# An autoregressive decoder step with a mixture of experts: the shared expert's down projection computed ahead of the expert loop and stored as the start value of the scatter target

**Trace summary.** How to read it: one execution, slowest core, us unless ns; L and a number is a source line. 1 busy time by engine, 2 the same in 40 slices (tenths; PEclk the granted TensorE clock), 3 DMA queues, 4 the chain that set the end, 5 groups by cost and what they waited for, 6 DMA issues and landing times.

```text
span 1206.8 us, 16595 instructions
## 1 busy us (share of the span) xinstructions
PE 1085.1 (90%) x5866; PEld 536.8 (44%) x5866; DVE 449.7 (37%) x1005; ACT 205.1 (17%) x445; POOL 261.1 (22%) x282
## 2 busy tenths in 40 slices
PE   5999899998999968999999988998899899889992
PEld 3455455556776556543333333333334333333330
DVE  0445775405553367322322322223122213221348
ACT  4311110003342023011111111111111111110110
POOL 1011222002204100222313231322223123313230
PEclk9999999996999989989999999999999999999996
DMA  9789799854655951779999999999999999999955
GB/s 317 275 299 331 250 347 278 248 164 179 226 143 176 357 225 68 300 301 380 370 370 391 383 388 363 391 384 368 367 383 383 364 357 390 384 352 367 337 108 222
DMA packets 80885, 370.73 MB, mean 307 GB/s; under 512 B 12897, under 2 KB 27278, under 8 KB 52647
## 3 DMA queue, kind: packets, MB, share of 16 engines
q1 hardware_dynamic: 47088, 258.50, 53.9%
q0 software_dynamic: 26848, 81.95, 24.9%
q10 hardware_dynamic: 6916, 29.84, 7.0%
HBM read 342.62 MB, written 66.02 MB: 339 GB/s over the span
## 4 chain that ended last, share of the span: by engine, by line
PE 57%; DMA 32%; DVE 6%; issue 2%; SPq 1%; ACT 1%; POOL 0%; ACTq 0%; DVEq 0%; POOLq 0%
DMA mem<-in_w_up_e 31%; PE pb L1480 15%; PE pb L1186 10%; PE pb L1341 4%; PE pb L1500 4%; PE pb L1190 3%; PE pb L1074 3%; PE pb L1101 2%; PE pb L1319 2%; PE pb L1412 2%; PE pb L1260 2%; PE pb L1541 1%; PE pb L1273 1%; SPq L602 1%; DVE mem L1784 1%
## 5 line engine op out<-in xcount | busy, mean ns | idle before, releaser
L1480 PE MATMUL pb<-mem 128*32 128x512 f32 (+2 forms) x1792 | 350.5, 604 | 25.9 <-DMA mem<-in_w_up_e 25.9
L1480 PEld LDWEIGHTS pb<-mem 128*32 128x32 f32 (+2 forms) x1792 | 119.9, 131 | 242.6 <-issue 242.6
L1500 PE MATMUL pb<-mem 128*32 128x512 f32 (+2 forms) x896 | 177.4, 597 | 2.6 <-issue 2.6
L1985 DVE SCALAR_TENSOR_TENSOR mem<-pb,mem 128x256 f32<-128x256 f32 x48 | 32.4, 675 | 321.3 <-ACT mem L1044 250.9
L1074 PE MATMUL pb<-mem 128*128 128x128 f32 (+2 forms) x649 | 97.3, 287 | 59.5 <-ACT mem L1033 26.6
L774 POOL DMA_INDIRECT y_d<-mem x48 | 69.8, 1454 | 301.9 <-DVE mem L1991 159.7
L1186 PE MATMUL pb<-mem 128*128 128x384 f32 x384 | 129.3, 491 | 0.0
L1074 PEld LDWEIGHTS pb<-mem 128*128 128x128 f32 (+2 forms) x649 | 74.3, 148 | 117.2 <-issue 50.9
L1500 PEld LDWEIGHTS pb<-mem 128*32 128x32 f32 (+2 forms) x896 | 56.9, 129 | 97.8 <-issue 97.8
L769 POOL DMA_INDIRECT mem<-h_d,mem x54 | 61.6, 1140 | 165.0 <-issue 135.6
L1186 PEld LDWEIGHTS pb<-mem 128*128 128x128 f32 x384 | 71.4, 191 | 57.1 <-issue 9.7
(11 more groups left out here) (263 smaller groups left out, 972.4 us busy)
## 6 DMA issues: line engine op xcount, KB each, us to landing
mem<-in_w_gate_e SPq DMA_DIRECT2D x64, 1024.0 KB, 15.9
mem<-in_w_up_e SPq DMA_DIRECT2D x64, 1024.0 KB, 24.3
mem<-in_w_down_e SPq DMA_DIRECT2D x64, 1024.0 KB, 22.2
mem<-in_w_ada SPq DMA_DIRECT2D x24, 1024.0 KB, 10.3
mem<-in_w_in SPq DMA_DIRECT2D x8, 1536.0 KB, 13.2
mem<-new_d POOLq DMA_DIRECT2D x16, 512.0 KB, 8.2
out<-in_cache_k_w ACTq DMA_DIRECT2D x8, 1020.0 KB, 7.4
out<-in_cache_v_w ACTq DMA_DIRECT2D x8, 1020.0 KB, 20.8
```

The lines of the kernel that those rows point to most:

```text
L1480: mm = eng.matmul(pb[t % 2][lo:hi, :].rearrange("p (q f) -> p q f", q=2), lhsT=xT[t][:, k, lo:hi], rhs=wgu[c][:, :, k, :], start=(k == 0), ...
L1500: mm = eng.matmul(pb[2 + half][lo:hi, :], lhsT=he[t][:, f, lo:hi], rhs=wdn[c][:, f, 512 * half:512 * half + 512], start=(f == 0), stop=(f ...
L1985: eng.scalar_tensor_tensor(out=hh[t].rearrange("p (k f) -> p f k", k=2), in0=pairs(pb[t % 2][:, FE:2 * FE]), scalar=gcol[t], in1=pairs(sge ...
```

**Old kernel.**

| | us |
|---|---|
| median of 3 runs | 1207.48 |
| lowest and highest | 1206.21, 1208.64 |
| the profiled execution's own time | 1208.64 |
| its span in the profile | 1206.8 |
| TensorE busy | 1085.1 (90%) |
| VectorE busy | 449.7 (37%) |
| ScalarE busy | 205.1 (17%) |
| GpSimd busy | 261.1 (22%) |
| chain that ended last: TensorE, DMA, VectorE | 57%, 32%, 6% |
| DMA over the whole span | 307 GB/s mean |

**Reference program.**

```python
def _moe(h, w_router, b_router, w_gate_e, w_up_e, w_down_e, w_gate_s, w_up_s, w_down_s):
    ...                                   # gates: top 8 of 64, in 4 of 8 groups
    def chunk_fn(args):
        xc, gc = args
        a = jnp.einsum('nd,edf->nef', xc, w_gate_e)
        b = jnp.einsum('nd,edf->nef', xc, w_up_e)
        hc = jax.nn.silu(a) * b * gc[..., None]
        return jnp.einsum('nef,efd->nd', hc, w_down_e)

    routed = lax.map(chunk_fn, (xp, gp)).reshape(-1, D)[:n]
    shared = (jax.nn.silu(xt @ w_gate_s) * (xt @ w_up_s)) @ w_down_s
    return (routed + shared).reshape(B_, T_, D)

    # in _trunk_layer
    x = x + g2 * _moe(h2, w_router, b_router, w_gate_e, w_up_e, w_down_e,
                      w_gate_s, w_up_s, w_down_s)
```

**Change tried.** The ten shared down products move from behind the loop to ahead of it, between the last shared gate and up product and the first transposes of gathered rows. They use four PSUM banks in turn (`YB`) instead of eight. ScalarE copies each product, without the factor `g2`, into one of three row buffers and writes each finished tile to `y_d`, in place of the zeros that were written there; only the 128 dummy rows behind the tokens are still zeroed. The adding scatters therefore add to the shared result, and the ten multiplications and ten additions of VectorE behind the loop are gone: the final `(y + z) * g2 + x` covers the shared part. `w_down_s` is loaded through the third slot of the weight ring behind the output projection's weights. The loads of the fourth expert's gate and up weights, whose buffer overlaps that slot, wait for the ten products. GpSimd, ScalarE and VectorE wait for the writes of the rows before they enter the loop.

```diff
@@ ring_items
-    items += [("wo", 0), ("wo", 1), ("wo", 2), ("sgate", 0), ("sup", 0)]
-    slots += [0, 1, 2, 0, 1]
+    items += [("wo", 0), ("wo", 1), ("wo", 2), ("sgate", 0), ("sup", 0), ("sdown", 0)]
+    slots += [0, 1, 2, 0, 1, 2]
@@ buffers
-        wd = at(m_hT, 2, D)
-        shared_t = [at(m_vr + 512 * i, 512) for i in range(2)]
+        y_row = [at(m_cv + 2 * NTOK + D * i, D) for i in range(2)] + [at(m_vr, D)]
@@ SyncE
+                elif kind == "sdown":
+                    dst = slot[:, 0:2 * D].rearrange("p (k n) -> p k n", k=2)
+                    src = a["w_down_s"].rearrange("z (k p) n -> p (z k) n", p=P)
...
             eng.wait_ge(s_zw, 16)
-            eng.wait_ge(s_sca, 16 * ZW)
+            eng.wait_ge(s_sca, 32)
             eng.wait_ge(s_scb, 16 * ZW)
             load_dn(1, first[1])
             load_dn(2, first[2])
             eng.wait_ge(s_su, 4)
             load_gu(2, first[2])
             load_dn(3, first[3])
+            eng.wait_ge(s_sd_, 2 * TILES)
             load_gu(3, first[3])
...
-            eng.wait_ge(s_gu, 3 * groups)
-            eng.dma_start(wd, a["w_down_s"].rearrange("z (k p) n -> p (z k) n", p=P)).then_inc(s_cst, 16)
             eng.wait_ge(s_all, 1)
@@ GpSimd
-            for to, done in ((y_d, s_sca), (z_d, s_scb)):
-                for r0 in range(0, TR, P):
-                    n = min(P, TR - r0)
-                    eng.dma_start(to[r0:r0 + n, :], zero[0:n, 0:D]).then_inc(done, 16)
+            for half in range(2):
+                eng.dma_start(y_d[NTOK:TR, 512 * half:512 * half + 512], zero[:, 0:512]).then_inc(s_sca, 16)
+            for r0 in range(0, TR, P):
+                n = min(P, TR - r0)
+                eng.dma_start(z_d[r0:r0 + n, :], zero[0:n, 0:D]).then_inc(s_scb, 16)
...
+            for i, tiles in enumerate(YROWS):       # the same two lines on ScalarE and VectorE
+                eng.wait_ge(s_yw[i], 16 * tiles)
             eng.wait_ge(s_meta, 2)
@@ ScalarE, behind the shared Silu
+            for j, tt in enumerate(ORDER):
+                if j >= 3:
+                    eng.wait_ge(s_yw[j % 3], 16)
+                for half in range(2):
+                    u = 2 * j + half
+                    eng.wait_ge(s_sd_, u + 1)
+                    eng.activation(y_row[j % 3][0:nt(tt), 512 * half:512 * half + 512], pb[YB[u % 4]][0:nt(tt), :],
+                                   ACT.Copy).then_inc(s_ysh, 1)
+                eng.wait_ge(s_ysh, 2 * j + 2)
+                eng.dma_start(y_d[tok(tt), :], y_row[j % 3][0:nt(tt), :]).then_inc(s_yw[j % 3], 16)
@@ TensorE, ahead of the first transposes
             shared_rest(1, 1)
+            ring_in(n_d)
+            wd = ring[slots_of[n_d]][:, 0:2 * D].rearrange("p (k n) -> p k n", k=2)
             eng.wait_ge(s_hs, 2)
+
+            def shared_down(u):
+                tt, half = ORDER[u // 2], u % 2
+                if u >= 4:
+                    eng.wait_ge(s_ysh, u - 3)
+                for f in range(2):
+                    mm = eng.matmul(pb[YB[u % 4]][0:nt(tt), :], lhsT=hs[:, f, tok(tt)], rhs=wd[:, f, 512 * half:512 * half + 512],
+                                    start=(f == 0), stop=(f == 1))
+                mm.then_inc(s_sd_, 1)
+
+            for u in range(10):
+                shared_down(u)
...
+            eng.wait_ge(s_ysh, 10)
             eng.wait_ge(s_meta, 2)
@@ TensorE, behind the loop
-            def shared_down(u):
-                ...
-            eng.wait_ge(s_ya, 3 * groups + 1)
-            eng.wait_ge(s_yd, 3 * groups + 1)
-            eng.wait_ge(s_cst, 32)
-            for u in range(2 * TILES):
-                shared_down(u)
@@ VectorE, behind the loop
-            for u in range(2 * TILES):
-                tt, cols = ORDER[u // 2], slice(512 * (u % 2), 512 * (u % 2) + 512)
-                n, s = nt(tt), int(tt == SAMPLE)
-                eng.wait_ge(s_sd_, u + 1)
-                eng.tensor_tensor(shared_t[u % 2][0:n, :], pb[u % 8][0:n, :], g2[s][0:n, cols], ALU.mult).then_inc(s_ysh, 1)
-                eng.wait_ge(s_ysh, u + 1)
-                link(eng.tensor_tensor(x_t[0:n, tt, cols], x_t[0:n, tt, cols], shared_t[u % 2][0:n, :], ALU.add))
```

More of the change, by code:

```diff
@@ L236, in wo_done @@
     return u + 1 + 3 * (u // 5 + 1)
+YB = (0, 1, 2, 3)
+YROWS = (2, 2, 1)
 def ring_items():
@@ L472, in build @@
         s_h2w = [sem(f"s_h2w{i}") for i in range(2)]
+        s_yw = [sem(f"s_yw{i}") for i in range(len(YROWS))]
         s_lg, s_rz, s_sc, s_su, s_sg, s_hs, s_sd_, s_ysh, s_M, s_G, s_gw, s_rT, s_meta = (
@@ L789, in _ @@
             added, also, copied = (eng.alloc_register(n) for n in ("added", "also", "copied"))
-            eng.reg_mov(added, 16 * ZW)
+            eng.reg_mov(added, 32)
             eng.reg_mov(also, 16 * ZW)
@@ L824, in _ @@
                 scatter(z_d, s_scb, 2, *fifth[1:])
-            eng.wait_ge(s_sca, 48 * groups + 16 * ZW)
+            eng.wait_ge(s_sca, 48 * groups + 32)
             eng.wait_ge(s_scb, 32 * groups + 16 * ZW)
@@ L1037, in _ @@
             eng.nop().then_inc(s_ya, 1)
+            for i, tiles in enumerate(YROWS):
+                eng.wait_ge(s_yw[i], 16 * tiles)
             eng.wait_ge(s_meta, 2)
@@ L1367, in _ @@
             router(TILES - 1)
-            n_g, n_u = (ring_uses(k, 0) for k in ("sgate", "sup"))
+            n_g, n_u, n_d = (ring_uses(k, 0) for k in ("sgate", "sup", "sdown"))
             eng.wait_ge(s_wg, 15)
@@ L2000, in _ @@
                 eng.wait_ge(s_ixm, i + 1)
-                eng.wait_ge(s_sca, 48 * i + 16 * ZW - 16)
+                eng.wait_ge(s_sca, 48 * i + 16)
                 eng.wait_ge(s_scb, 32 * i + 16 * ZW - 16)
@@ L2009, in _ @@
                     x_evac(t, i + 1)
-                eng.wait_ge(s_sca, 48 * i + 16 * ZW)
+                eng.wait_ge(s_sca, 48 * i + 32)
                 eng.wait_ge(s_scb, 32 * i + 16 * ZW)
```

**Predicted.** The prediction took the weight stream to bound the loop, so a delay ahead of it shifts the whole loop: 1207.5 + 17.5 ahead of the loop - 5.5 behind it = 1219.5 us, range 1214 to 1224.

**After the run.** Slower: a run takes 0.83% more time than it did.

| | before | after |
|---|---|---|
| median us | 1208.06 (4 runs) | 1217.47 (4 runs) |
| lowest to highest us | 1206.21 to 1209.05 | 1215.32 to 1218.15 |
| ratio after / before | | 1.0083, 95% interval 1.0063 to 1.0103 |
| profiled execution: time, span | 1208.64, 1206.8 | 1213.8, 1212.0 |

The kernel is slower by 10.0 us by the ratio (0.0083 x 1208; interval 7.6 to 12.4 us); the medians lie 9.4 us apart.

What follows compares the result with a forecast made beforehand.

Steps and rivals of the forecast that it cites:

- The main cause: Ahead of the expert loop: the 40 moved matmuls find no TensorE gap and delay the second iteration's loads by 17.5 us.
- 2 us for the clock: Ahead of the loop: the granted clock around the first transposes may move the 17.5 us by 2 us.
- The loop does not give it back: In the loop: whole loop shifts; the opposing case, stream catches up and hides the shift, gives 1202 us (faster: chance 0.04).
- the reason given: In the loop: the weight stream is the limit and sets the pace, from a DMA share of 1.01 at 373 GB/s.
- The tail gives back little: Behind the loop: VectorE starts its final sum earlier, its fifteen operations stay; saving at most 6.1 us, taken as 5.5.
- the 512 KB loads: Behind the loop: they take up to 7.6 us to land and may hold the second tile back by 1 to 2 us.
- The landing of the small tile: Behind the loop: VectorE can start when the first, small tile lands, 2.5 us behind the second issue, about 1179.3.
- The terms left out: Zero writes that fall away and the earlier 1 MB weight load lie off this path; no time was added for them.

**Why the prediction was right.**

The forecast was 1219.5 us, slower; the measured median was 1217.47 us, 9.4 us over the kernel before (+10.0 by the ratio, against +12 forecast). Its terms, one by one:

- **The main cause, named rightly: TensorE work in one piece ahead of the expert loop is paid nearly in full.** This is what made the kernel slower. The forecast put 17.5 us for the ten shared down products between the last shared gate and up product and the first transposes. In the profile of the changed kernel this piece takes 19.07 us, and the first weight loads for the second iteration leave 15.5 us later (39.86 against 24.34 us behind the same load of the first). With the kernel before and only these matmuls added at that place, the time was 1223.41 against 1206.63 us, ratio 1.0148 (1.0123 to 1.0173), +17.9 us. The forecast allowed 2 us for the clock, without saying in which direction; it came out as two effects against each other. Before, the stretch from 512 to 519 us, with the transposes, had a granted clock of 0.52, near the lower level of 1.2 GHz, and eight transposes took 1.97 us; the first expert product, too, began at that level and took 12.03 us. After, the low stretch fell on the start of the shared product (0.59 from 506.2 to 510), which made the piece 1.5 us longer than its 17.52 us behind the loop, and the transposes (1.04 us for eight) and the first expert product (10.68 us) ran at full clock, which with the pauses between them made about 3.5 us less.
- **The loop does not give it back.** The forecast said so because the second iteration's loads are released by TensorE, and the DMA engines are already empty when it releases them. After the change the DMA share just ahead of this release was 0.13, and TensorE's waits for weights in the loop were 26.9 us against 25.9 before. From its second iteration's first load to the first y_d load the loop took 642.43 us, against 640.55 before; that is spread, as it took 642.91 in the kernel where only the shared products behind the loop were left out.
- **But the reason given was too broad.** The forecast said that from the first release on the stream sets the pace, and took that from a DMA share of 1.01. The share can't show it: before, it was 1.01 from 537 to 577 us as well, where TensorE waited for no weights. With the same amount of work in one piece between the eighth and the ninth iteration the kernel took only 5.2 us more (3.1 to 7.4), and the waits fell from 25.9 to 14.6 us; with 16 matmuls spread over the iterations it took 0.7 us more (-1.3 to +2.8). So the loop hides TensorE work once TensorE has run up against the stream. In the first iterations TensorE sets the pace (38.2 us each, where in the kernel before no wait for weights ended before 657.98 us), and a delay ahead of them also delays the first release of buffers. The buffers are full and the DMA engines empty (share 0.03 from 531 to 536 us before), so the stream can do nothing useful meanwhile; in the middle of the loop it fills buffers during the piece, and the next four iterations run at 38.2 us without a wait. The place of the work, and not that it is one piece, makes it cost its full time.
- **The tail gives back little, sized rightly.** The forecast took 5.5 us out of at most 6.1. Behind the loop, 17.52 us of TensorE and twenty VectorE operations are gone, but the first y_d load must wait for the last scatter, and VectorE's fifteen final operations, about 3.66 us for each of five tiles, remain. From the first y_d load to the end of VectorE it took 27.36 us before and 21.31 us after, 6.05 us less; with the shared products of the tail left out and nothing added, the whole kernel took 5.1 us less (3.0 to 7.2). The forecast read the 512 KB loads as taking up to 7.6 us; that figure is the median of four, and in the changed kernel, where it is 7.2, no later tile held VectorE up: 18.3 us for the five tiles is VectorE's work alone.
- **The landing of the small tile** was taken as 2.5 us. The z_d load of 128 KB in the changed kernel took 2.5 us too. The Trainium skill, in "DMA: Bandwidth & Descriptors", section "Anatomy of one DMA — SWDGE (gpsimd) path", puts a transfer at about 2.0 us plus its bytes at 436 GB/s; that makes 2.3 us for 128 KB, an estimate from that page, for a transfer issued by another engine than here. The measured 2.5 us decides, here 0.2 us above it.
- **The terms left out** (the row writes, ScalarE's copies, the earlier weight load, the zeros no longer written, the withheld load) were put at nothing, and no run timed them alone. +17.9 and -5.1 us for the two main parts make +12.8, against +10.0 (7.6 to 12.4) for the whole change, so together they cost nothing that shows; a gain or loss of a few us is not excluded.

**What to carry to other kernels.**

Before moving work from behind a streamed loop to ahead of it, read two idle times: how much of it is hidden behind the loop (here 17.5 us of TensorE gave back only 5 us, for the scatters and loads beside it had to be waited for anyway), and whether the stream has run empty where the work would go (here the DMA share was 0.03 just ahead of the first release of buffers, and the work was paid nearly in full). A DMA share near 1 does not say that the engine waits for the stream; the waits and the landing times do. The free place is where the engine waits for the stream: here 12 waits of up to 3.0 us in 16 iterations took 16 matmuls in small pieces for nothing. Lay two profiles over each other at a common instruction just ahead of the change before reading positions; here they differed by 6.2 us before the change had begun.

**What the runs showed of the hardware.**

Some short waits for the weight stream slow the TensorE work that follows them. The kernel before, TensorE's timeline at three of them (idle before in brackets), and the granted clock of the stretches that follow the first two:

```profile
699.23 8.79 PE L1480 MATMUL pb<-mem 128*64 128x512 f32 x32 [2.96 <-DMA mem<-in_w_up_e]
...
740.45 7.09 PE L1480 MATMUL pb<-mem 128*64 128x512 f32 x32 [1.24 <-DMA mem<-in_w_up_e]
...
1028.74 7.09 PE L1480 MATMUL pb<-mem 128*64 128x512 f32 x32 [2.89 <-DMA mem<-in_w_up_e]
```

```profile
699.20:703.00 3.80, 3.77 (x12) 1.50 (x14) 0.00 (x0) 0.00 (x0) 0.10 (x1) 0.60 1.05 313
703.00:708.00 5.00, 5.00 (x25) 1.72 (x21) 0.00 (x0) 0.00 (x0) 1.33 (x1) 0.96 1.04 327
740.40:747.50 7.10, 7.05 (x33) 2.69 (x33) 0.00 (x0) 0.00 (x0) 1.45 (x1) 1.00 1.04 335
```

The same 32 instructions took 8.79 us behind an idle time of 2.96 us, where the granted clock was 0.60 at first, a mean of the two levels 1.2 and 2.4 GHz, and 7.09 us at full clock behind 1.24 us. But the length of the wait doesn't decide it alone: of the seven waits of 2.8 to 3.0 us in the kernel before, four were followed by a slow group (8.43 to 8.79 us) and three by one of 7.09 us. Behind waits of at most 1.9 us no slow group came in any of these kernels. The Trainium skill, in "TensorE: Matmul & The Clock Gate", section "HAM oscillation — how this bites in real kernels", tells of a matmul kernel whose waits for DMA put TensorE back to the lower clock, so that what follows a wait runs cold; the trace agrees for four of these seven waits, with 8.79 against 7.09 us for the first.

With one matmul put into each iteration ahead of the wait for weights, the longest wait was 1.9 us, the slow groups in the loop were gone, and the gate and up products took 343.5 us in all instead of 350.5. About 6.3 of these 7.0 us are the four slow groups; the rest lies in the first iteration's product. A slow group cost this loop no time, though: the next wait was shorter by as much. A pair of iterations with one slow group took 42.9 and 39.5 us in the kernel before, a pair without one 41.2 and 41.2 us in the changed kernel.

The granted clock also fell at the end of the shared gate and up products, around a pause of less than 1 us. Before, TensorE had been busy up to 0.88 us ahead of the transposes at 512.31, and they ran at the low level (0.50 from 512.3 to 522.4 us). After, the clock fell inside the pause of 0.97 us ahead of the shared product and came back about 3 us into it (0.51 from 506.2 to 509.4, 1.00 from 509.4 to 512). With only the 40 matmuls put in at that place, behind a pause of 0.88 us, it did not fall (1.00 from 512 to 530 us). What sets it off there stays open.
